# Ends of stages: the weight split for the second unit behind the normed input's low part, memory's split a group later, and the last adds, root and scaling in another order

### What is the reference?

```python
# first block, layers 0 and 1 (mixer: indexed sparse attention + spatial gate, then HGRN2)
h = rms_norm(x, mix_norm[l]);  x = x + mixer(h @ w_in) @ w_out
x = x + conv_ffn(rms_norm(x, ffn_norm[l]), w_up, conv_w, conv_b, w_down)   # width 2816
# after the two: x = rms_norm(x, final_norm)
# second block, layers 2 and 3 (forgetting attention, then MoBA; both also attend to a memory of 256 rows)
xn = rms_norm_2(h, norm_mix[i]);  mn = rms_norm_2(mem, norm_mem[i]);  mkv = mn @ w_mem_kv[i]
h = h + heads(xn @ w_in, mkv) @ w_out[i]
gu = rms_norm_2(h, norm_ffn[i]) @ w_gate_up[i]
h = h + (silu(gu[..., :D_FF_2]) * gu[..., D_FF_2:]) @ w_down[i]
# the end
def rms_norm_2(x, g):
    return x * rsqrt(mean(x * x, axis=-1) + 1e-6) * g
return rms_norm_2(h, norm_final)
```

### Which lines change?

In `norm`, VectorE works the split for the second unit of the stage that follows (`low(u - 1)`) behind `norm_low` and ahead of the reciprocal; it is taken away from where it stood, which was in the last unit of the mixer stages (`u < 18`, `s < 11`, `u not in (0, 2, 19)`) and in the last group of the feed-forward parts (`elif g`). In unit 2 of layer 1's mixer the split stands ahead of a wait for `lng_ready` and the scans. The memory's high and low parts are made after group 1, while its row sums, root and reciprocal stay after group 0. At the end, the three adds of tile 0 and of the first half of tile 1 come before any scaling, the root's table is asked for ahead of them, the two partial sums are joined by the bias of the root, and the first half of tile 1 is multiplied by the gain on VectorE and by the row factor on ScalarE. Each stored piece has a semaphore of its own.

```diff
@@ -252,7 +252,7 @@
     att_clear, o_sq, o_sum, o_root, gate_silu = (sem(n) for n in ("att_clear", "o_sq", "o_sum", "o_root", "gate_silu"))
     f_parts, f_expd, rows_ready = sem("f_parts"), sem("f_expd"), sem("rows_ready")
     act_step, dve_step = sem("act_step"), sem("dve_step")
-    out_stored, final_ready = sem("out_stored"), sem("final_ready")
+    out_stored, final_ready = sem("out_stored"), [sem(f"final_ready{n}") for n in range(4)]
 
 
     def tall(w, c0, n):
@@ -965,7 +965,7 @@
             u += 3 * GROUPS
         for t in range(TT):
             for h in range(2):
-                sp.wait_ge(final_ready, 2 * t + h + 1)
+                sp.wait_ge(final_ready[2 * t + h], 1)
                 c = slice(512 * h, 512 * (h + 1))
                 sp.dma_start(out[0, t * P:(t + 1) * P, c], xs[:, t, c]).then_inc(out_stored, 16)
         sp.wait_ge(out_stored, 64)
@@ -1129,12 +1129,13 @@
             if l in MEMORY_NORM:
                 act.wait_ge(mem_loaded, 32)
                 norm_rms(mem, mem_rms)
+            group(1)
+            if l in MEMORY_NORM:
                 for k in range(KT):
                     c = MEM2 + KT * (l - 1) + k
                     last = act.activation(y_high[:, k, :], memT[:, k, :], ACT.Copy, scale=cols[:, c:c + 1])
                     if k % 2:
                         last.then_inc(norm_high, 1)
-            group(1)
             with act.Fori(0, PAIRS) as i:
                 group(2, i)
                 group(3, i)
@@ -1422,14 +1423,20 @@
                             last.then_inc(empty, 1)
             norm(6 + 3 * (l - 2), done + 1, FFN2 + KT * (l - 2), FIRST["out", l] + 3 + RING)
             ffn(l)
+        link(act.activation(rms[:, :], eps[:, 0:1].broadcast_to([P, TT]), ACT.Sqrt))
         for t in range(TT):
             for h in range(2):
                 act.wait_ge(final_added, 2 * t + h + 1)
                 c = slice(512 * h, 512 * (h + 1))
-                last = act.activation(xs[:, t, c], x[:, t, c], ACT.Square, accum_out=part_sum[:, 2 * t + h:2 * t + h + 1])
-            last.then_inc(row_rms, 1)
-            act.wait_ge(final_scaled, 2 * t + 1)
-            act.activation(rms[:, t:t + 1], sumsq[:, t:t + 1], ACT.Sqrt, bias=eps[:, 0:1], scale=1.0 / D).then_inc(row_rms, 1)
+                z = 2 * t + h
+                link(act.activation(mem[:, t, c], x[:, t, c], ACT.Square, accum_out=part_sum[:, z:z + 1]))
+                if h == 0:
+                    link(act.activation(sumsq[:, t:t + 1], part_sum[:, z:z + 1], ACT.Identity, bias=eps[:, 0:1],
+                                        scale=1.0 / D))
+            act.activation(rms[:, t:t + 1], part_sum[:, z:z + 1], ACT.Sqrt, bias=sumsq[:, t:t + 1],
+                           scale=1.0 / D).then_inc(row_rms, 1)
+        act.wait_ge(final_scaled, 3)
+        act.activation(xs[:, 1, 0:512], xs[:, 1, 0:512], ACT.Copy, scale=row_rstd[:, 1:2]).then_inc(final_ready[2], 1)
 
 
     @block.vector
@@ -1468,18 +1475,17 @@
         def norm(n, gain, u):
 
             norm_low(n, xn_high, xn_low, gain)
+            low(u - 1)
             inverse(n)
-            if u is not None:
-                low(u)
+            low(u)
 
         def inverse(n):
 
             dve.wait_ge(rms_ready, SCALED[n])
             dve.reciprocal(rstd[:, :], rms[:, :]).then_inc(rstd_ready, 1)
 
-        def memory_norm(n, m, gain):
-            dve.wait_ge(mem_rms, m + 1)
-            dve.reciprocal(mem_rstd[:, :], rms[:, :]).then_inc(mem_ready, 1)
+        def memory_low(n, gain):
+
             for k in range(KT):
                 dve.wait_ge(norm_high, 4 * n + k // 2 + 1)
                 last = dve.scalar_tensor_tensor(y_low[:, k, :], memT[:, k, :], cols[:, gain + k:gain + k + 1],
@@ -1591,14 +1597,17 @@
                                   ALU.subtract).then_inc(gate_ready, 1)
                 if g == GROUPS - 1:
                     low(a + 4)
-                if g:
+                elif g:
                     low(a + 5, i)
 
             links = 3 if l < 2 else 2
             group(0)
             if l in MEMORY_NORM:
-                memory_norm(MEMORY_NORM[l], l - 1, MEM2 + KT * (l - 1))
+                dve.wait_ge(mem_rms, l)
+                dve.reciprocal(mem_rstd[:, :], rms[:, :]).then_inc(mem_ready, 1)
             group(1)
+            if l in MEMORY_NORM:
+                memory_low(MEMORY_NORM[l], MEM2 + KT * (l - 1))
             with dve.Fori(0, PAIRS) as i:
                 before = steps[0]
                 loop[0], loop[1] = i, 2 * links
@@ -1738,7 +1747,8 @@
                             z = 2 * (2 * p + e) + t
                             last = dve.tensor_reduce(negmax[:, z:z + 1], o[:, cut[t]], AX.X, ALU.max, negate=True)
                         last.then_inc(neg_ready, 1)
-            low(u + RING - 1)
+            if u < 18:
+                low(u + RING - 1)
             if u == 13:
                 for k in range(4):
                     dve.wait_ge(gm_high, k + 1)
@@ -1881,6 +1891,8 @@
                               y_high[:, 2 * p:2 * p + 2, :].bitcast(F), ALU.subtract).then_inc(bank_empty[f.bank], 1)
 
         for u in range(20):
+            if u == 2:
+                low(base + u + RING - 1)
             if u in (2, 9):
                 half = u // 9
                 dve.wait_ge(lng_ready, half + 1)
@@ -1921,7 +1933,7 @@
                 scaled((name, 1, j), (h_b if name == "f" else h_q)[:, 2 * j:2 * j + 2, :])
             if u == 12:
                 heads_sum(0)
-            if u:
+            if u not in (0, 2, 19):
                 low(base + u + RING - 1)
             if u == 10:
                 gates(0)
@@ -1934,6 +1946,7 @@
 
 
         norm_low(5, xn_high, xn_low, JOINT)
+        low(FIRST["mem", 2] + 1)
         low(FIRST["mem", 2] + 2)
         row_norm(1, x)
         dve.nop().then_inc(x_done, 1)
@@ -1989,7 +2002,7 @@
                             last.then_inc(neg_ready, 1)
                 if s < 9:
                     low(FIRST[name, l, n] + RING)
-                elif s < 12:
+                elif s < 11:
                     low(FIRST["out", l] + s - 9 + RING)
                 if s == 0 and l == 2:
                     dve.wait_ge(f_expd, 1)
@@ -2013,23 +2026,35 @@
             if l == 2:
                 norm(8, MIX2 + KT, FIRST["mem", 3] + 2)
 
-        for t in range(TT):
-            for h in range(2):
-                o, empty = full((("down", 3), t, h))
-                c = slice(512 * h, 512 * (h + 1))
-                dve.tensor_tensor(x[:, t, c], x[:, t, c], o[:, :], ALU.add).then_inc(final_added, 1)
-            dve.wait_ge(row_rms, 2 + 2 * t)
-            dve.tensor_tensor(sumsq[:, t:t + 1], part_sum[:, 2 * t:2 * t + 1], part_sum[:, 2 * t + 1:2 * t + 2],
-                              ALU.add).then_inc(final_scaled, 1)
-            dve.wait_ge(row_rms, 3 + 2 * t)
-            link(dve.reciprocal(row_rstd[:, t:t + 1], rms[:, t:t + 1]))
-            dve.wait_ge(gain_loaded, 32)
-            dve.wait_ge(final_added, 2 * t + 2)
-            for h in range(2):
-                c = slice(512 * h, 512 * (h + 1))
-                last = dve.scalar_tensor_tensor(xs[:, t, c], x[:, t, c], row_rstd[:, t:t + 1], row_gain[:, c],
-                                                ALU.mult, ALU.mult).then_inc(final_ready, 1)
-            dve.nop().then_inc(final_scaled, 1)
+        def last_added(t, h):
+
+            o, empty = full((("down", 3), t, h))
+            c = slice(512 * h, 512 * (h + 1))
+            dve.tensor_tensor(x[:, t, c], x[:, t, c], o[:, :], ALU.add).then_inc(final_added, 1)
+
+        def last_scaled(t, h):
+
+            c = slice(512 * h, 512 * (h + 1))
+            dve.scalar_tensor_tensor(xs[:, t, c], x[:, t, c], row_rstd[:, t:t + 1], row_gain[:, c],
+                                     ALU.mult, ALU.mult).then_inc(final_ready[2 * t + h], 1)
+
+        last_added(0, 0)
+        last_added(0, 1)
+        last_added(1, 0)
+        dve.wait_ge(gain_loaded, 32)
+        dve.wait_ge(final_added, 3)
+        dve.tensor_tensor(xs[:, 1, 0:512], x[:, 1, 0:512], row_gain[:, 0:512], ALU.mult).then_inc(final_scaled, 1)
+        last_added(1, 1)
+        dve.wait_ge(row_rms, 2)
+        dve.reciprocal(row_rstd[:, 0:1], rms[:, 0:1]).then_inc(final_scaled, 1)
+        dve.wait_ge(final_scaled, 2)
+        last_scaled(0, 0)
+        last_scaled(0, 1)
+        dve.wait_ge(row_rms, 3)
+        dve.reciprocal(row_rstd[:, 1:2], rms[:, 1:2]).then_inc(final_scaled, 1)
+        dve.wait_ge(final_scaled, 3)
+        dve.wait_ge(final_added, 4)
+        last_scaled(1, 1)
 
     block.__exit__(None, None, None)
 
```

### What does the profiler show before the change?

The page is one execution under the profiler, slowest core; times in us unless marked ns, Lnnn a source line. Parts: engine busy times, 40 slices in busy tenths (PEclk is TensorE's granted clock), DMA queues, the critical chain, the costliest instruction groups (busy, mean ns, idle before and its releaser), DMA issues.

```text
span 1363.0 us, 23442 instructions
## 1 busy us (share of the span) xinstructions
PE 1308.3 (96%) x9508; PEld 1212.4 (89%) x9508; DVE 910.5 (67%) x1247; ACT 696.3 (51%) x925; POOL 17.8 (1%) x34
## 2 busy tenths in 40 slices
PE   6999999999889999999999999999999999999997
PEld 6898799999789998899989887999998887899996
DVE  3786587777678876877786655655556654555555
ACT  5464554444768565644446654733335544533332
POOL 2000000000000001000000000000000000000000
PEclk9999999999989999999999999999999999999999
DMA  8643455555443347455545333455554434455550
GB/s 280 204 139 118 150 166 177 186 186 188 148 150 102 119 132 255 154 185 185 185 159 180 116 135 124 153 192 191 185 189 157 143 133 139 158 188 186 186 188 36
DMA packets 168920, 223.12 MB, mean 164 GB/s; under 512 B 5240, under 2 KB 150784, under 8 KB 168720
## 3 DMA queue, kind: packets, MB, share of 16 engines
q1 hardware_dynamic: 166624, 216.44, 48.1%
q0 software_dynamic: 1936, 5.54, 1.3%
q10 hardware_dynamic: 288, 0.12, 0.0%
HBM read 221.02 MB, written 1.06 MB: 163 GB/s over the span
## 4 chain that ended last, share of the span: by engine, by line
PE 85%; DVE 7%; ACT 5%; issue 2%; DMA 1%; DVEq 0%; SPq 0%; ACTq 0%
PE bank L379 26%; PE bank L380 25%; PE bank L381 25%; DVE wlow L1457 3%; ACT whigh L1035 2%; PE bank L798 2%; PE bank L568 1%; PE bank L608 1%; PE bank L594 1%; DVE conv_b L1573 1%; PE bank L453 1%; DMA raw<-in_ikiw 1%; PE bank L672 0%; ACT conv_a L1116 0%; DVE x L1539 0%
## 5 line engine op out<-in xcount | busy, mean ns | idle before, releaser
L1457 DVE TENSOR_TENSOR wlow<-raw,whigh 128x2048 fp32r<-128x2048 f32 (+1 forms) x203 | 460.8, 2280 | 221.1 <-ACT whigh L1035 221.0
L1035 ACT ACTIVATE whigh<-raw 128x2048 fp32r<-128x2048 f32 (+1 forms) x203 | 384.2, 1903 | 338.0 <-PE bank L381 336.8
L379 PE MATMUL bank<-xn_high,whigh 128*128 128x256 f32 x1928 | 551.3, 286 | 5.3 <-DVE wlow L1457 2.9
L380 PE MATMUL bank<-xn_low,whigh 128*128 128x256 f32 x1928 | 546.5, 283 | 0.0
L381 PE MATMUL bank<-xn_high,wlow 128*128 128x256 f32 x1928 | 546.3, 283 | 0.0
L379 PEld LDWEIGHTS bank<-xn_high,whigh 128*128 128x128 f32 x1928 | 370.7, 192 | 12.4 <-issue 5.0
L380 PEld LDWEIGHTS bank<-xn_low,whigh 128*128 128x128 f32 x1928 | 370.8, 192 | 1.3
L381 PEld LDWEIGHTS bank<-xn_high,wlow 128*128 128x128 f32 x1928 | 370.6, 192 | 0.0
L379 PE MATMUL bank<-whigh,g_high 128*128 128x512 f32 x352 | 138.1, 392 | 3.6 <-DVE g_low L1590 3.6
L380 PE MATMUL bank<-wlow,g_high 128*128 128x512 f32 x352 | 137.4, 390 | 0.0
L381 PE MATMUL bank<-whigh,g_low 128*128 128x512 f32 x352 | 137.0, 389 | 0.0
(11 more groups left out here) (259 smaller groups left out, 1362.0 us busy)
## 6 DMA issues: line engine op xcount, KB each, us to landing
raw<-in_ffn_w_up SPq DMA_DIRECT2D x44, 1024.0 KB, 5.2
raw<-in_w_gate_up SPq DMA_DIRECT2D x44, 1024.0 KB, 5.1
raw<-in_ffn_w_down SPq DMA_DIRECT2D x22, 1024.0 KB, 5.0
raw<-in_w_down SPq DMA_DIRECT2D x22, 1024.0 KB, 4.9
raw<-in_c_w_in SPq DMA_DIRECT2D x16, 1024.0 KB, 5.5
raw<-in_ab_w_in SPq DMA_DIRECT2D x14, 1024.0 KB, 5.8
raw<-in_w_in_fox SPq DMA_DIRECT2D x10, 1024.0 KB, 5.4
raw<-in_w_in_moba SPq DMA_DIRECT2D x10, 1024.0 KB, 5.1
```

The source lines that it names most:

```text
L379: pe.matmul(o, lh, rh, start=start, stop=False)
L380: pe.matmul(o, lh, rl, start=False, stop=False)
L1035: act.activation(whigh[s][:, 0:w], raw[s][:, 0:w], ACT.Copy).then_inc(w_high, 1)
L1457: dve.tensor_tensor(wlow[s][:, 0:w], raw[s][:, 0:w], whigh[s][:, 0:w].bitcast(F), ALU.subtract).then_inc(w_low, 1)
```

### How fast was the old version?

| | before |
|---|---|
| time, median of 3 runs | 1364.88 us |
| profiled execution: own time / span | 1365.07 us / 1363.0 us |
| granted clock of TensorE, mean | 0.993 of full speed |
| PE (TensorE matmul) busy | 1308.3 us, 96% of the span |
| PEld (weight load) busy | 1212.4 us, 89% |
| DVE (VectorE) busy | 910.5 us, 67% |
| ACT (ScalarE) busy | 696.3 us, 51% |
| mean rate of the DMA queues | 164 GB/s |
| `wlow` split on DVE, 128x2048, x203 | 460.8 us in all, 2280 ns each |
| `whigh` split on ACT, 128x2048, x203 | 384.2 us in all, 1903 ns each |

### Did it help?

Faster: a run takes 1.5% less time than it did.

The changed kernel took 1344.49 us (median of 4 runs, 1343.73 to 1346.39). The kernel before took 1366.03 us (median of 4 runs, 1362.6 to 1367.7). The ratio is 0.9848, with a 95% interval of 0.9825 to 0.9871: faster by 1.5%, and by 21.5 us between the medians. The forecast was 1347.0 us, with a range of 1343.0 to 1353.5 us. The profiled execution itself took 1343.73 us, with a span of 1341.9 us, 21.1 us less than the 1363.0 us of before.

What follows compares the result with a forecast made beforehand. The prediction took TensorE, busy for 96% of the span, to bound the kernel, so its waits counted. The terms 10.3 + 2.2 + 2.7 + 2.7 gave 17.9 us, so 1347.0 us, with a range of 1343.0 to 1353.5 us.

Steps and rivals of the forecast that it cites:

- The seven ends: At the seven inner stage ends TensorE waits for adds to x; moving the split behind the low parts wins all 10.3 us.
- The moved split comes in time: Split needed only when the first unit is done, nearly 6 us of matmuls later; it and the reciprocal should be on time.
- The two waits for weight splits: TensorE's 6.5 us: 3.5 in layer 1's mixer, counted as 2.2 won; 3.0 after layer 1's memory split, counted as 2.7.
- the next split: In layer 1's mixer, the split after the one taken ahead, now behind the level work, becomes late by about 1.3 us.
- The last norm: At the kernel's end, adds at once, root with its table there and scaling on two engines: last scaling ends 2.7 us earlier.
- The early table load: At the kernel's end, the root finds its table already there; part of the 2.7 us counted for the end.
- The way to the other side: Second unit's slot freed some 8 us later; if that reached TensorE at three ends, 24 us lost, 1371 us; slower: chance 0.02.

### Why was the prediction right, and where its steps were off?

The main cause of the gain is that the adds to x no longer stand behind a weight split on VectorE. With the split put back ahead of the adds at all seven ends, and the rest of the change kept, the kernel took 1357.38 us, 12.9 us more than the 1344.49 us of the changed kernel (12.0 us more between the two profiled spans). The other three parts were each put back alone: the split behind the wait and the scans in layer 1's mixer cost 3.7 us, memory's split between groups 0 and 1 cost 5.5 us, and the old order of the last adds, root and scaling cost 2.5 us. These four sum to 24.6 us against a gain of 21.5 us; the trace of each holds falls of the clock that the changed kernel's trace has not, and the one with memory's split put back a late load as well.

**The seven ends.** The forecast counted TensorE's waits for these adds, 10.3 us in all, as the gain. The waits did go to zero, but the stages became shorter by more than that. With the splits put back, feed-forward part 2 and layer 3's mixer were 1.73 and 1.74 us longer, and feed-forward parts 0 and 1 were 1.46 and 1.48 us longer; layer 2's mixer took 130.68 us against 128.96 in a trace where the clock did not fall. With 1.73 us taken for the mixers of layers 0 and 1 as well, where falls of the clock hide the size, that is 11.6 us. This term was mis-sized by 1.3 us: the wait that the profile lists (1.6 and 1.3 us) is shorter than what an end without it saves, by some 0.15 us each.

**The moved split comes in time.** The forecast held that it would be done before TensorE needs the second unit, and that the reciprocal behind it would not be late. At the end of layer 0's mixer the split ended at 165.88 and the reciprocal then still waited 0.34 us for the root. No new wait for a second unit appeared.

**The two waits for weight splits.** The forecast took 4.9 us of their 6.5. In layer 1's mixer 3.5 us became 1.1, which is the 2.4 us that it forecast as 2.2; the next split is late behind the level work, by 1.1 us where 1.3 was foreseen. In feed-forward part 1, 2.9 us (the forecast had 3.0) became 0.3, which is 2.6 where 2.7 was foreseen.

**The clock, which the forecast left out.** It counted waits and nothing behind them. In the trace of before, TensorE stood still for 3.5 us in layer 1's mixer, until 385.4, and the granted clock was 0.50, the lower level of 1.2 GHz, from 384 to 390; behind the 2.9 us wait in feed-forward part 1 it was 0.50 too, from 555 to 557.5. With neither wait the changed kernel shows 1.00 at both places. The rests that waits leave unexplained there are 2.0 us (6.15 less 1.73 and 2.4) and 1.2 us (5.30 less 1.47 and 2.6). With the 3.5 us wait put back alone, the half clock came back with it. This is the missing step.

The removed waits were not the only ones that the clock fell behind. Behind the 1.1 us wait that is left in layer 1's mixer the changed kernel's trace shows no fall, but the three traces with the ends, memory's split or the old order of the last norm put back do. These are two stretches of the one with memory's split put back, whose wait ended at 387.5; the third number from the right in each is the granted clock:

```profile
387.50:390.00 2.50, 2.46 (x14) 2.49 (x15) 2.50 (x5) 1.70 (x6) 0.00 (x0) 0.64 0.55 129
390.00:392.00 2.00, 2.00 (x13) 2.00 (x13) 2.00 (x2) 2.00 (x3) 0.00 (x0) 0.59 1.01 355
```

The stage then took 158.25 us in place of 156.77. So taking the long wait out saved 2.0 us of half clock in the changed kernel's trace, and only some 0.5 us where the clock falls behind the short wait as well.

Over whole executions, the one execution of the kernel before with a mean clock of 0.997 took 1362.48 us, and two of the changed kernel at the same mean clock took 1343.73 and 1344.32: a difference of 18.2 to 18.8 us, against the 17.9 us forecast from waits alone. The six other executions of before whose clock is on record had 0.992 or 0.993 and took 1364.82 to 1367.35 us, while the changed kernel's had 0.995 to 0.997. So some 3 us of the 21.5 us are likely the clock's, and the clock is likely the main reason why 1344.49 us lies below the 1347.0 us of the forecast. The execution of before at 0.997 also suggests that half clock does not follow the long waits every time.

The Trainium skill, "TensorE: Matmul & The Clock Gate", section "What's actually happening", says that activity decides between the two levels and that the throttled one is the default. The six traces agree with the first: before the last matmul, each fall to 0.50 begins inside a wait of TensorE of 1.0 to 3.5 us, or less than 2 us behind the end of one.

**The clock also took something back.** Waits of 1 to 2 us are followed by a fall in some executions and not in others. In layer 2's mixer the waits are the same in all traces (2.1 us for `f_p`, 1.4 us for `f_v`). The changed kernel fell there, to 0.66 from 740 to 745, and took 130.53 us; the run with only the last norm's old order put back did not fall and took 128.96 us. So 1.6 us of the end's gain does not show in the changed kernel's trace of that stage, which is why it reads 130.53 against 130.70 before. The clock fell here in three of the four traces with the adds ahead of the split and in neither of the two with the split ahead of the adds, so whether the change itself makes this fall likelier stays open. The first stretch is the changed kernel's, and the second the same 5 us of the stage in the run with the last norm's old order put back:

```profile
740.00:745.00 5.00, 4.45 (x21) 3.12 (x22) 2.26 (x8) 2.96 (x5) 0.00 (x0) 0.66 0.16 54
```

```profile
742.30:747.30 5.00, 4.46 (x34) 3.74 (x35) 3.60 (x10) 4.26 (x11) 0.00 (x0) 1.00 0.17 56
```

**The last norm.** The forecast put the end of the last scaling 3.5 us behind the last matmul and the gain at 2.7 us. The last scaling ended 3.14 us behind it (6.14 before), which is 3.0 us won, but the end of the span followed 3.07 us later where it had followed 2.43 us before. The net is 2.36 us. Two pieces now become ready at the same moment, and SyncE issues their stores one after the other: the last issue ended 0.83 us behind the last scaling, and 0.37 us before the change. These are the changed kernel's last three stores, then the last one of before:

```profile
1338.00 1.66 SPq L970 DMA_DIRECT2D out_dram<-xs  x3
```

```profile
1360.61 0.33 SPq L970 DMA_DIRECT2D out_dram<-xs  x1
```

The early table load did what was foreseen: the root of tile 0 has no load in front of it. The Trainium skill, "ScalarE: Activation LUTs", section "What ACT_TABLE_LOAD costs", gives 1283 ns for the load and 1380 ns for a drain. With the old order put back the load took 1.28 us, and the root started 0.02 us behind it, so in this trace only the first of the two is seen.

**The way to the other side, a load that comes late because its slot is freed later.** The forecast feared 24 us, 8 us at each of three ends. The delay was real, but cost little. At the end of layer 1's mixer the load of the fifth unit is issued 6.4 us behind the fourth add, where it had been 3.3 us ahead of it before the change, which is 9.7 us later where 8 were foreseen, and there it meets the loads of the memory: from issue to landing it took 7.9 us in the changed kernel's trace and 5.0 us before. It landed at 522.90, and ScalarE used it from 523.00. In three of the traces with the moved split ScalarE was held by this load; its rounding of it came on time, 0.2 us late and 1.9 us late. In the changed kernel's own trace TensorE came last, by 0.1 us, so this load has no room left. The issue of that load by SyncE, before the change and after:

```profile
515.10 0.37 SPq L922 DMA_DIRECT2D raw<-in_ffn_w_down  x1
```

```profile
515.02 0.37 SPq L922 DMA_DIRECT2D raw<-in_ffn_w_down  x1
```

Added up, the profiled spans differ by 11.6 (ends) + 5.0 (waits for splits) + 2.4 (last norm) + 2.1 us (net of clock falls and the first stage's scatter) = 21.1 us. The 2.1 is the rest; the stages give it as 2.0 in layer 1's mixer, 1.2 in feed-forward part 1 and 0.5 in the first stage, less 1.6 in layer 2's mixer. How much of the rest a single execution shows is left to chance; no run held the clock fixed.

### What carries over to other kernels?

Where a short piece of work is awaited by the critical engine and a long piece that is needed only later stands ahead of it on the same in-order engine, the length of that piece and the need for it in the rows are enough to forecast what swapping them brings; here it came out within 1.3 us of 10.3. A wait of the matmul engine should be priced with what its clock does behind it: here a wait of 3.5 us cost some 2 us more, one of 1.6 us at a stage's end cost 0.15 us more, and waits of 1.1 and 1.8 us inside a stage cost some 1.5 us more in some traces and nothing in others. When a buffer is freed later, look at which other loads its refill will meet.

### What did the runs show that was not expected?

- Waits of 1 to 2 us are followed by half clock in some executions only: mixer 1 took 156.77 us without such a fall behind its 1.1 us wait (changed kernel) and 158.25 and 158.26 us with it (memory's split put back, the last norm's old order put back). The mean granted clock of an execution tells of this: runs with the memory part put back took 1345.83 us at 0.999 and 1352.28 us at 0.993.
- A stage without such a wait repeats to 0.01 us between kernels (feed-forward 3 took 189.56 or 189.57 us in all six traces), so the differences of a few microseconds between these traces come from a few places and not from the whole span.
